# A state-space scan whose per-head rows come by DMA, with time steps moved into the selection stage

**Profile.** How to read it: one execution, slowest core, us unless ns; L and a number is a source line. 1 busy time by engine, 2 the same in 40 slices (tenths; PEclk the granted TensorE clock), 3 DMA queues, 4 the chain that set the end, 5 groups by cost and what they waited for, 6 DMA issues and landing times.

```text
span 2548.1 us, 33805 instructions
## 1 busy us (share of the span) xinstructions
PE 2372.2 (93%) x13080; PEld 1978.2 (78%) x13080; DVE 1812.8 (71%) x2739; ACT 1302.7 (51%) x2066; POOL 989.7 (39%) x632
## 2 busy tenths in 40 slices
PE   6989889999998889999999899999999988999999
PEld 5777767887777667787887667799878876677997
DVE  4677659974777659977666766599476667666993
ACT  5445554445455453445555455466455554555663
POOL 1342255631432345532533254234335333542342
PEclk9999999999999999999999899999999998999999
DMA  5245459974345459974543214545545432244554
GB/s 186 83 124 157 132 159 321 325 263 125 88 125 156 130 170 318 303 251 140 159 132 109 91 60 147 174 149 189 183 134 174 123 109 90 69 157 146 175 183 139
DMA packets 260543, 410.89 MB, mean 161 GB/s; under 512 B 12704, under 2 KB 135840, under 8 KB 260256
## 3 DMA queue, kind: packets, MB, share of 16 engines
q1 hardware_dynamic: 245952, 355.78, 44.7%
q0 software_dynamic: 14432, 52.96, 6.1%
HBM read 407.65 MB, written 1.05 MB: 160 GB/s over the span
## 4 chain that ended last, share of the span: by engine, by line
PE 49%; DVE 32%; ACT 10%; issue 6%; POOL 1%; DMA 1%; DVEq 0%; SPq 0%; ACTq 0%
PE bank L623 48%; DVE arena L1742 7%; DVE w_lo L1716 7%; ACT w_hi L1161 4%; DVE prob L1742 3%; DVE tmp L1734 3%; DVE probT L1742 2%; DVE tmp L1742 2%; DVE arena L1734 2%; ACT prob L1164 1%; ACT arena L1163 1%; PE bank L695 1%; ACT L1163 1%; DVE prob L2354 1%; POOL w_lo L2507 1%
## 5 line engine op out<-in xcount | busy, mean ns | idle before, releaser
L623 PE MATMUL bank<-w_hi,arena_r 128*128 128x512 f32 (+1 forms) x3584 | 1155.6, 397 | 55.0 <-DVE w_lo L1716 17.8
L2507 POOL TENSOR_TENSOR w_lo<-raw,w_hi 128x1024 fp32r<-128x1024 f32 (+1 forms) x240 | 595.6, 2482 | 915.7 <-ACT w_hi L1161 914.9
L1161 ACT ACTIVATE w_hi<-raw 128x1024 fp32r<-128x1024 f32 (+1 forms) x672 | 697.6, 1051 | 487.4 <-PE bank L623 473.1
L1716 DVE TENSOR_TENSOR w_lo<-raw,w_hi 128x1024 fp32r<-128x1024 f32 x432 | 614.3, 1430 | 397.7 <-ACT w_hi L1161 386.3
L623 PEld LDWEIGHTS bank<-w_hi,arena_r 128*128 128x128 f32 x3584 | 680.0, 191 | 218.5 <-DVE w_lo L1716 30.5
L623 PE MATMUL bank<-w_lo,arena_r 128*128 128x512 f32 (+1 forms) x1792 | 700.3, 391 | 0.0
L623 PE MATMUL bank<-arena_r,w_hi 128*128 128x256 f32 x3648 | 678.0, 288 | 5.6 <-DVE arena_r L1742 3.1
L623 PEld LDWEIGHTS bank<-arena_r,w_hi 128*128 128x128 f32 x3648 | 575.6, 194 | 26.8 <-issue 24.2
L623 PE MATMUL bank<-arena_r,w_lo 128*128 128x256 f32 x1824 | 518.9, 284 | 0.0
L623 PEld LDWEIGHTS bank<-w_lo,arena_r 128*128 128x128 f32 x1792 | 342.7, 191 | 65.1 <-issue 0.5
L623 PEld LDWEIGHTS bank<-arena_r,w_lo 128*128 128x128 f32 x1824 | 353.0, 194 | 0.0
(11 more groups left out here) (195 smaller groups left out, 2323.8 us busy)
## 6 DMA issues: line engine op xcount, KB each, us to landing
raw<-in_w_in SPq DMA_DIRECT2D x284, 512.0 KB, 3.7
raw<-in_w_up SPq DMA_DIRECT2D x132, 512.0 KB, 4.6
arena<-in_w_ada POOLq DMA_DIRECT2D x96, 512.0 KB, 6.2
raw<-in_w_down SPq DMA_DIRECT2D x88, 512.0 KB, 4.8
raw<-in_w_gate SPq DMA_DIRECT2D x44, 512.0 KB, 5.7
raw<-in_w_out SPq DMA_DIRECT2D x32, 512.0 KB, 4.2
raw<-in_w_so SPq DMA_DIRECT2D x32, 512.0 KB, 4.0
raw<-in_w_ro SPq DMA_DIRECT2D x16, 512.0 KB, 5.1
```

Of the source, the lines that this page charges most:

```text
L623: return e.matmul(out, lhsT, rhs, start=start, stop=stop, skip_group_check=skip)
L1161: return e.activation(out, in_, func, scale=scale)
L1716: e.tensor_tensor(w_lo[u % SPLIT][:, 0:n * width], raw[u % RAW][:, 0:n * width], h.bitcast(F32), ALU.subtract).then_inc(*up("lo_by_vector" ...
L2507: e.tensor_tensor(w_lo[u % SPLIT][:, 0:n * width], raw[u % RAW][:, 0:n * width], h.bitcast(F32), ALU.subtract).then_inc(*up("lo_by_gpsimd" ...
```

**Starting point.**

- median of 3 runs: 2539.73 us (2537.69 to 2545.6)
- profiled execution: 2550.28 us, span 2548.1 us
- mean granted TensorE clock: 0.977
- PE busy: 2372.2 us (93%)
- DVE busy: 1812.8 us (71%)
- ACT busy: 1302.7 us (51%)
- POOL busy: 989.7 us (39%)
- scan of layer 0 of the second kind: about 1445 to 1512 us of the span

**Reference program.**

```python
# first kind: latent attention of 8 heads (scores, softmax, values), beside a convolution and a retention
# second kind:
o_attn = dsa_attention(q, k, v, iq, ik, iw, n_keep) @ w_attn_o[l]   # selection of 64 keys, then 16 heads
dt = jax.nn.softplus(dt_raw + dt_bias[l])                           # 256 tokens x 32 heads
a_dt = dt * -jnp.exp(a_log[l])
# ssd_scan, one chunk of 256 tokens, 32 heads in 4 groups:
a_cs = jnp.cumsum(a, axis=-1)
decay = jnp.exp(segsum(a))                  # exp(cs[t] - cs[s]) for s <= t
cb = jnp.einsum("bclgn,bcsgn->bgcls", cm, bm)
y = jnp.einsum("bgcls,bgrcls,bcsgrp->bclgrp", cb, decay, xs * dt)
y = (y + xs * d_skip) * jax.nn.silu(z)      # then a norm for each group, and w_ssm_o
```

**Patch.** The time sums are stored to DRAM, and ScalarE's queue fetches them back, two heads in a transfer, alike on all 128 partitions, into four buffers; the two spreading matmuls of each head are gone, and VectorE reads the row from SBUF. The decays have five buffers, and the matmuls of y stand four heads behind. The linear `dt` and the time steps go ahead of and into the selection stage; TensorE's turn of the sums stands ahead of attention. Two z groups (`z_c`) leave the selection's filler and become filler of the scan. In the first kind's attention, the probabilities are scaled and turned one head later, and VectorE takes the reciprocal of a head after the next head's scores are there to work on.

```diff
@@ program
+        run(stage("linear", l, "dt"))
+        steps = stage("time_steps", l)
+        some(steps, 1)
         filler = chain(*[stage("linear", l, n) for n in ("q2", "k2", "v2", "z_b")])
...
-        weave(stage("select", l), (filler, 2.1))
-        run(filler)
-        run(stage("linear", l, "dt"))
-        filler, steps = chain(stage("linear", l, "xbc_a"), stage("linear", l, "xbc_b")), stage("time_steps", l)
-        some(steps, 1)
+        weave(stage("select", l), (filler, 1.7))
+        weave(filler, (steps, 1.4))
+        run(steps)
+        filler = chain(stage("linear", l, "xbc_a"), stage("linear", l, "xbc_b"))
         weave(stage("attention", l), (filler, 0.8))
         run(filler)
         silu = stage("xbc_silu", l)
-        weave(stage("linear", l, "z_a"), (silu, 0.5), (steps, 1.5))
+        weave(stage("linear", l, "z_a"), (silu, 0.5))
         run(silu)
-        run(steps)
         run(stage("chunk_scores", l))
         run(stage("turn_x", l))
-        filler = stage("linear", l, "ga")
-        weave(stage("scan", l), (filler, 0.3))
+        filler = chain(stage("linear", l, "ga"), stage("linear", l, "z_c"))
+        weave(stage("scan", l), (filler, 0.33))
@@ LINEARS2
-            ("z_b", "w_in2", C2_Z + 768, 256, 5, D, 256),
+            ("z_b", "w_in2", C2_Z + 768, 256, 3, D, 256),
+            ("z_c", "w_in2", C2_Z + 1536, 256, 2, D, 256),
@@ TensorE, time_steps
                 q.wait_ge(*at("time sums", l))
-                q.wait_ge(*at("attention probT", l, AH - 1))
+                q.wait_ge(*at("head copied", l, 7))
@@ TensorE, scan
-                for h in range(SH + 2):
+                for h in range(SH + 4):
                     if h < SH:
-                        bank = banks[3 + h % 3]
-                        q.wait_ge(*(at("decay args", l, h - 3) if h > 2 else at("x turned copied", l, 7)))
-                        row = row_of[:, h:h + 1].to_broadcast([SH, P])
-                        q.wait_ge(*at("time sums lo", l))
-                        mm(bank[:, 0, :], row, cs_parts[0], True, False)
-                        mm(bank[:, 0, :], row, cs_parts[1], False, True).then_inc(*up("pe_scan", "steps spread", l, h))
-                    if h >= 2:
-                        hh = h - 2
+                        yield
+                    if h >= 4:
+                        hh = h - 4
...
-                        f = flat(prob[hh % 3])
+                        f = decays[hh % 5]
@@ ScalarE
+                e.dma_start(A["sums"][l], cs).then_inc(*up("sums_stored", "time sums stored", l, by=16))
+            def ask_rows(l, j):
+                e.dma_start(step_rows[j % 4], A["sums"][l, 2 * j:2 * j + 2, :].rearrange("h s -> (h s)").partition_broadcast(
+                    P).rearrange("p (h s) -> p h s", h=2)).then_inc(*up(f"rows_landed{j % 4}", "step rows landed", l, j, by=16))
+            def chunk_scores(l):
+                q.wait_ge(*at("masked", l, AH - 1))
+                q.wait_ge(*at("time sums stored", l))
+                for j in range(4):
+                    ask_rows(l, j)
+                yield
...
             def scan(l):
-                for h in range(SH + 2):
+                for h in range(SH + 4):
                     if h < SH:
-                        f = flat(prob[h % 3])
+                        f = decays[h % 5]
                         q.wait_ge(*at("decay args", l, h))
                         act(f[:, 0:384], f[:, 0:384], ACT.Exp).then_inc(*up("ac_scan", "decays", l, h))
+                        if h % 2 and h // 2 + 4 < SH // 2:
+                            ask_rows(l, h // 2 + 4)
                     yield
@@ VectorE, mla (the first kind's attention)
-                for i in range(HEADS + 2):
+                for i in range(HEADS + 3):
+                    if 1 <= i <= HEADS:
+                        h = i - 1
+                        st = stat[h % 4]
+                        q.wait_ge(*at("mla exp", l, h))
+                        e.reciprocal(st[:, 6:8], st[:, 4:6]).then_inc(*up("ve_mla", "mla recip", l, h))
                     if i < HEADS:
...
-                        q.wait_ge(*at("mla exp", l, h))
-                        e.reciprocal(st[:, 6:8], st[:, 4:6]).then_inc(*up("ve_mla", "mla recip", l, h))
-                        yield
+                        yield
@@ VectorE, chunk_scores
-                mine("ve_steps")
-                e.tensor_copy(row_of, ident[0:SH, 0:SH]).then_inc(*up("ve_scan", "identity rounded", l))
-                e.tensor_copy(cs_parts[0], cs).then_inc(*up("ve_scan", "time sums hi", l))
-                mine("ve_scan")
-                tt("ve_scan", ("time sums lo", l), cs_parts[1], cs, cs_parts[0].bitcast(F32), ALU.subtract)
@@ VectorE, scan
-                        f, ps = flat(prob[h % 3]), banks[3 + h % 3]
-                        q.wait_ge(*at("steps spread", l, h))
+                        f, row = decays[h % 5], step_rows[h // 2 % 4][:, h % 2, :]
+                        q.wait_ge(*at("step rows landed", l, h // 2))
                         q.wait_ge(*at("ncs copied", l))
-                        if h > 2:
-                            q.wait_ge(*at("y made", l, h - 3))
-                        ts("ve_scan", ("decay args", l, h), f[:, 0:S], ps[:, 0, :], ncs[:, h:h + 1], 0.0, ALU.add, ALU.min)
+                        if h > 4:
+                            q.wait_ge(*at("y made", l, h - 5))
+                        ts("ve_scan", ("decay args", l, h), f[:, 0:S], row, ncs[:, h:h + 1], 0.0, ALU.add, ALU.min)
```

More of the change, by code:

```diff
@@ L321 @@
 LINEARS2 = [("iq", "w_in2", C2_IQ, 512, 1, D, 512), ("ik", "w_in2", C2_IK, 256, 1, D, P),
+            ("dt", "w_in2", C2_DT, 256, 1, D, P),
             ("q2", "w_in2", C2_Q, 512, 2, D, 512), ("k2", "w_in2", C2_K, 512, 2, D, 512),
-            ("v2", "w_in2", C2_V, 512, 2, D, 512), ("z_b", "w_in2", C2_Z + 768, 256, 5, D, 256),
-            ("dt", "w_in2", C2_DT, 256, 1, D, P), ("xbc_a", "w_in2", C2_XBC, 256, 4, D, 256),
+            ("v2", "w_in2", C2_V, 512, 2, D, 512), ("z_b", "w_in2", C2_Z + 768, 256, 3, D, 256),
+            ("xbc_a", "w_in2", C2_XBC, 256, 4, D, 256),
             ("xbc_b", "w_in2", C2_XBC + 1024, 256, 8, D, 256), ("z_a", "w_in2", C2_Z, 256, 3, D, 256),
-            ("ga", "w_in2", C2_GA, 512, 2, D, 512), ("w_ao", "w_ao", 0, 512, 2, D, 512),
+            ("ga", "w_in2", C2_GA, 512, 2, D, 512), ("z_c", "w_in2", C2_Z + 1536, 256, 2, D, 256),
+            ("w_ao", "w_ao", 0, 512, 2, D, 512),
             ("gm", "w_in2", C2_GM, 512, 2, D, 512), ("w_so", "w_so", 0, 512, 2, D_IN, 512),
@@ L391 @@
     + [f"raw_landed{i}" for i in range(RAW)] + [f"side_landed{i}" for i in range(2)]
-    + [f"mod_landed{i}" for i in range(6)]
+    + [f"mod_landed{i}" for i in range(6)] + ["sums_stored"] + [f"rows_landed{i}" for i in range(4)]
     + ["unit_used", "result_made", "pe_norm", "pe_turned", "pe_sums", "pe_latent", "pe_mla", "pe_conv", "pe_retention", "pe_modulation", "pe_heads",
@@ L408, in build @@
         units, linears, bank_order = weight_plan(A)
-        last_in_5 = [max(s for s in range(linears[l, "iq"].first_slot, linears[l, "dt"].first_slot) if bank_order[s][0] == 5)
+        last_in_5 = [max(s for s in range(linears[l, "iq"].first_slot, linears[l, "xbc_a"].first_slot) if bank_order[s][0] == 5)
                      for l in range(DEPTH)]
@@ L426, in build @@
         head_ss = sb("head_ss", [P, 8, 8])
-        side_at = nc.sbuf_base
         side = [sb(f"side{i}", [P, UNIT]) for i in range(2)]
@@ L503, in build @@
         xtok = region(6144, TT, D_IN)
+        step_in, step_exp = region(17920, S)[0:SH, :], region(18176, S)[0:SH, :]
         dts = side[0][:, 0:2 * S].rearrange("p (a b) -> p a b", a=2)
@@ L513, in build @@
         ik_turned = flat(tmp[4])[:, 0:TT * P].rearrange("p (t k d) -> p t k d", t=TT, k=2)
+        decays = [flat(b) for b in (prob[0], prob[1], prob[2], probT[0], probT[1])]
         lg, dec_e, dec_neg = small[:, 0:8], small[:, 8:16], small[:, 16:24]
         iw = small[:, 32:32 + TT * IH]
-        cs_parts = [region(12288 + S * i, S, mem=arena_r)[0:SH, :] for i in range(2)]
-        row_of = nc.alloc_sbuf_tensor_at("row_of", [P, SH], F32R, offset=side_at + 2 * S * 4)[0:SH, :]
+        step_rows = [b.rearrange("p (a b) -> p a b", a=2) for b in (side[0][:, 2 * S:4 * S], region(12288, 2 * S),
+                                                                    side[1][:, 0:2 * S], side[1][:, 2 * S:4 * S])]
         acol = small[0:SH, 64:65]
@@ L752, in linear @@
                     yield from tokens_out(l, name, hid, mix2, lambda i: turn_heads(l, HEADS_AT[name] + i - 2))
-                elif name in ("xbc_a", "xbc_b", "z_a", "z_b"):
+                elif name in ("xbc_a", "xbc_b", "z_a", "z_b", "z_c"):
                     yield from columns_out(l, name, hid, mix2)
@@ L874, in mla @@
                         yield
-                    if 1 <= i <= HEADS:
-                        h = i - 1
+                    if 2 <= i < HEADS + 2:
+                        h = i - 2
```

(58 more changed lines are left out.)

**After the run.** The kernel now needs 0.61% less time.

| | before | changed |
|---|---|---|
| median | 2542.66 us (4 runs, 2537.69 to 2548.18) | 2523.68 us (4 runs, 2522.63 to 2525.94) |
| profiled execution, its span | 2550.28 us, 2548.1 us | 2522.77 us, 2521.0 us |
| mean granted TensorE clock | 0.977 | 0.976 |
| PE busy | 2372.2 us (93%) | 2328.1 us (92%) |
| DVE busy | 1812.8 us (71%) | 1822.1 us (72%) |

The ratio is 0.9939 [0.9919, 0.9958]: faster by 0.6%, 15.5 us of 2542.66 by the ratio (19.0 us between the medians).

A forecast was written before the change was run, and what follows sets the result against it. The scan was taken as bound by TensorE, busy 29.68 of 30 us. Terms 10 + 4 - 3 + 2 = 13 us a layer, 26 in all, shaded to 23, gave 2517 us, 8 times in 10 between 2501 and 2533.

The forecast's parts named there:

- shaded to 23 us: Whole kernel: the summed gain of 26 us over two layers was lowered to 23 us.
- The two matmuls cost 0.23 to 0.43 us a head, 10 us a layer: Scan: dropping each head's two spreading matmuls over 32 heads saves 7 to 14 us a layer, taken as 10.
- The other engines have room: Scan: VectorE 17.77, ScalarE 12.68 and GpSimd 16.57 of 30 us busy leave room for the longer pipeline.
- Moving the time steps frees VectorE ahead of the chunk scores, 4 us a layer: Ahead of the chunk scores: TensorE works 2.22 of 5 us while VectorE finishes the steps; moving them gains 4 us.
- The multiply of 2.49 us: Ahead of the chunk scores: one VectorE operation of the time steps, counted in the 4 us a layer gain.
- Most of the steps fit in selection; 3 us a layer: Selection: VectorE busy 22.66 of 40 us takes most steps; TensorE's wait for the sums ahead of attention costs 3 us.
- The two z groups only move: Selection to scan: TensorE is full where they leave and nearly full where they arrive; no gain or loss counted.
- 2 us a layer in the first kind's attention: First block's attention: TensorE lost 4.1 us to late probabilities; a lag of one head more returns about 2 us.
- The fear that the row transfers would hold up ScalarE: Scan: part of the strongest contrary case, with the layers ending near 2552 us; slower was given 0.06.

**Why the time came within the range, and which terms were wrong.**

The prediction of 2517 us (2501 to 2533) held, and so did its direction: 2523.68 us was measured. It was a sum of a gain in the scan (20 us), a gain from moving the time steps (8 us), a charge for a new wait (6 us) and a gain in the first kind's attention (4 us), shaded to 23 us. The result is 15.5 us by the ratio, 0.9939 [0.9919, 0.9958].

**The main cause: the scan no longer spends TensorE on spreading rows, and about half of what was won was lost again to a wait that moving the time steps made.** Three kernels that add the parts one after the other show it. With the new scan and the new attention of the first kind alone the kernel took 0.9891 of the kernel before (28 us less; 24 were forecast). With the two z groups moved to the scan as well it took 0.9837 (another 14 us less; none was forecast). With the time steps moved as well, which is the whole change, it took 0.9939 (26 us more; a gain of 2 was forecast). The last step is clear of the noise, [0.98, 0.9875] against [0.9919, 0.9958]; the middle one is not, [0.9854, 0.9928] against [0.98, 0.9875], and rests on the traces. With the old scan put back alone the kernel took 1.0056, so in the whole change the new scan is worth 1.2% (some 30 us).

So the scan was forecast well, and the time steps badly. That the sum still came within its range is partly luck: a loss some 28 us larger than the sum had it for the steps stood against 14 us from the z groups, which the sum put at nothing, a scan that gave somewhat more, and 3 us of shading.

**"The two matmuls cost 0.23 to 0.43 us a head, 10 us a layer": right in kind, somewhat too small.** From the first of the last z units to the linear behind the scan the old scan took 104.7 / 106.1 us with the same linears, the new one 92.9 / 92.5: 11.8 and 13.6 us. Of these, 8.7 and 10.2 us lie in the scan and the rest ahead of it, where VectorE no longer rounds the time sums for the spreading matmuls: TensorE was idle 2.5 us there with the old scan and not at all with the new one. The forecast did not have this. TensorE's idle time in that stretch rose from 5.8 to 11.2 us (gaps between its matmul records, layer 0), so its work fell by 17.2 us, 0.54 us for each of 32 heads. Counted straight, from the start of a head's first spreading matmul to the start of the matmul behind the pair, it is 0.43 us at the median in the kernel before: the price by share of the head was the right one, and the one taken from a linear's records (0.114 us each) was not. A third of the 17.2 us was not collected, because VectorE took over as the limit. In the old scan TensorE was busy 29.71 of 30 us with VectorE at 16.93; in the new one 25.23 against 24.17, and the chain of waits runs over VectorE's operations. The five buffers and the longer lag of y were not tested apart from the rest.

**"The other engines have room": false for VectorE.** Reading the row from SBUF made its 64 argument operations a layer dearer, not cheaper. Over the whole trace they took 47.3 us from PSUM (128 of them, 412 ns each) and 82.4 us from SBUF (34.5 + 22.5 + 13.8 + 11.6 us). The trace has two kinds: 56 of the 128 overlap no work of GpSimd (by 20 ns or more) and take 0.31 us on average; the 72 that overlap an elementwise operation of GpSimd take 0.99 us, up to 2.41 us beside a split of a weight unit, which itself takes 2.4 us. From PSUM the operation took the same with such an overlap and without, 0.34 us for 128 columns and 0.48 us for 256. In the Trainium skill, the page "SBUF — State Buffer", section "SBUF: two separate sides", says that VectorE and GpSimd share a pair of SBUF ports that one of them holds for a whole instruction, and the page "VectorE: DVE Perf Modes", section "Mode 2×_2P — use both read ports for one tensor", that a `tensor_scalar` from SBUF uses both ports and one from PSUM cannot. The trace agrees in both respects: the operation that GpSimd left alone was shorter from SBUF than from PSUM (0.28 against 0.34 us for 128 columns), and only the one from SBUF was held up, for as long as a whole split. No kernel was run that takes GpSimd's work away, so the length of the scan without the collision is not known.

**"Moving the time steps frees VectorE ahead of the chunk scores, 4 us a layer": not there in this change.** With the new scan and the steps in their old place, the stretch from the last z groups to the linear behind the scan took 92.9 / 93.1 us, against 92.9 / 92.5 us with the steps moved. The gap read from the kernel before, TensorE working 2.22 of 5 us while VectorE finished the steps, had closed without the move, and it was the two z groups that closed it: with them in the scan VectorE began the steps 1.7 us earlier and took 16.2 us for them instead of 17.6, and TensorE went from the z units straight to the turn; with them back in selection it waited 2.7 us. The multiply of 2.49 us that the forecast counted is an operation of 0.41 us, which it took in the other layer of the same trace; in the layer that was read it ran beside a split of GpSimd of 2.43 us. With the old scan the move of the steps did seem to help: 104.7 us instead of 100.1 plus the 11.6 us of four z units that came in, so 7.0 us in layer 0 and 3.7 in layer 1, but those kernels differ in the place of the z groups too. I priced one part of the change against a kernel without the others.

**"Most of the steps fit in selection; 3 us a layer": the step that failed by most.** It cost 11.2 us a layer: 125.4 us from the first linear of the layer to the first behind selection, against 114.2 with the steps put back. I had read 22.66 of 40 us busy on VectorE as room. But the steps were placed at the end of the selection and mostly behind its filler; the same change took four units, 11.6 us, from that filler, and put a wait for the result into TensorE's program ahead of attention. TensorE stood 9.4 us and ran at 1.2 GHz for the next 7.6 us in layer 0 and 5.1 us in layer 1, where its matmuls took longer. The gain from the z groups that left was eaten whole: 125.4 us before and after. With the turn alone moved behind attention, selection took 114.6 us, but attention 4.2 and 6.0 us more (ratio 0.9885): program order on TensorE made about half of the loss. The rest goes with VectorE's queue, where the first masks stand behind the steps: TensorE waited 2.1 us for them there.

**"The two z groups only move": their work does, but they are not neutral.** With the steps in their old place the kernel took 0.9837 with the z groups in the scan and 0.9891 with them in selection, 0.54% or some 14 us, by ratios whose intervals overlap; the traces have 7.4 and 5.8 us in the two layers. It does not come from gaps that they fill. Out of selection they saved 11.5 us a layer, and into the scan they brought 10.5 and 10.9 us: 6.5 and 6.8 in the scan itself, which has room beside VectorE, and 4.0 and 4.1 in the linears behind it. The gain is the wait for the time sums that went away with the slower clock behind it, 4.7 and 2.9 us ahead of the scan, and 1.8 and 2.4 us in attention that stay unexplained. That the wait went because other weight units fell to GpSimd is read from the traces and not tested. With the steps in selection, it is the other way round: z groups back in selection gave 0.9902 against 0.9939 (intervals overlap), and TensorE stood 3.8 us instead of 9.4.

**"2 us a layer in the first kind's attention": about 1, if anything.** Put back alone, this part changed the attention stretch from 101.8 to 102.7 / 102.9 us and the ratio to 0.9946, not to be told from 0.9939. Kernels that all have the new attention differ by 1.7 us in that stretch, so neither 1 nor 2 us is shown.

The fear that the row transfers would hold up ScalarE did not come true: each issue took 0.33 us at the median, a transfer landed after 3.7 us, and VectorE waited for none in the scan.

**What to carry to other kernels.**

Room on an engine over a window says little about work that must be finished at a given place of another engine's program: ask how many units of filler stand between the start of the work and the wait for it, and don't shorten that filler in the same change. Work taken off the limiting engine is worth only its distance to the next one, so cost the next engine with its new operands: an operation moved from PSUM to SBUF operands can become dearer beside a busy GpSimd. Before a long operation in a trace is priced, look for the same one elsewhere: 2.49 us in one layer was 0.41 us in the other. Moving filler also moves which engine splits which weight unit, and with that when another engine is done. Where a change has several parts, put each back alone: here the whole was 0.6% faster, and without one of its parts 1.6%.

**What the runs showed of the hardware that was not expected.**

- A VectorE `tensor_scalar` in float32 on 128 partitions took 0.28 us (128 columns) and 0.35 us (256) from SBUF when GpSimd was still, 0.34 and 0.48 us from PSUM, and from SBUF 0.99 us on average, up to 2.41 us, when an elementwise operation of GpSimd overlapped it.
- In a stand of 9.4 us on TensorE the granted clock fell to 0.50, and it stayed there for 7.6 us (layer 0) and 5.1 us (layer 1) of work behind it; a stand of 2.1 us in another kernel was followed by 6.8 us at 0.50.
- A VectorE `scalar_tensor_tensor` of 32x256 float32 took 0.41 us, and 2.48 us where a split of 2.37 us on GpSimd began 0.15 us before it.
- Code that no kernel altered (gate0 to w_down of the first kind, layer 1) took either 140.7 to 141.0 us or 148.4 us in the profiled executions of eight kernels. Where it took 148.4 us, TensorE waited 2.7 us for VectorE and then had 3.4 us at a granted clock of 0.50, and had neither otherwise. A difference of 7 us between two profiles need not come from the change.
- A row pair of 2 KB in DRAM, fetched alike to 128 partitions (256 KB written), landed in 3.6 to 4.3 us at the median, about as fast as a 512 KB unit of the input weights (3.7 us).
